# A decoder layer: quarters of the convolution's taps between attention steps, all x tiles at the start, and a reordered head

**Profile.** One profiled execution on the slowest core, in us unless ns is written; L12 is line 12 of the kernel. 1 busy time (PEld: TensorE's weight loads), 2 busy tenths in 40 slices (PEclk: granted clock), 3 DMA queues, 4 the chain that ended last, 5 costly groups with the idle time before them and its releaser, 6 DMA issues.

```text
span 2214.0 us, 34246 instructions; the slowest of 8 cores (2206.5 to 2214.0 us)
## 1 busy us (share of the span) xinstructions
PE 2020.7 (91%) x14196; PEld 1185.3 (54%) x14196; DVE 886.1 (40%) x1576; ACT 428.2 (19%) x755; POOL 89.0 (4%) x171
## 2 busy tenths in 40 slices
PE   1277998689899999999998999999999999999997
PEld 1244565556665666665445666544666654566643
DVE  1424899576647212214883111233111124311178
ACT  1312000245545111110564000000000000000012
POOL 1000000000000000000000000000000000000000
PEclk9998999799999999999999999999999999999999
DMA  9995844559952347339335645332475424453432
GB/s 184 206 192 102 131 69 75 83 105 171 171 106 64 58 81 134 73 58 209 146 121 114 129 119 153 77 68 53 89 134 98 77 39 76 77 95 67 88 113 114
DMA packets 36263, 238.95 MB, mean 108 GB/s; under 512 B 4904, under 2 KB 7464, under 8 KB 8496
## 3 DMA queue, kind: packets, MB, share of 16 engines
q0 software_dynamic: 24944, 171.60, 44.3%
q1 hardware_dynamic: 11168, 65.17, 9.1%
HBM read 388.02 MB, written 25.70 MB: 187 GB/s over the span
## 4 chain that ended last, share of the span: by engine, by line
PE 74%; DVE 13%; DMA 6%; issue 3%; ACT 3%; DVEq 0%; SPq 0%; ACTq 0%; POOLq 0%
PE quad L559 57%; PE quad L641 5%; DMA xs<-xin 5%; PE quad L740 4%; PE quad L823 4%; DVE Y L1172 2%; DVE tW L1357 1%; DMA ring<-wa 1%; PE quad L569 1%; DVE XR L1475 1%; ACT mergedT L1036 1%; DVE tmp L1466 1%; PE quad L696 1%; DVE stats L1096 1%; DVE Y L1337 1%
## 5 line engine op out<-in xcount | busy, mean ns | idle before, releaser
L559 PE MATMUL quad<-mergedT,ring 128*128 128x384 bf16 x4224 | 689.2, 326 | 7.4 <-ACT mergedT L1036 6.0
L559 PEld LDWEIGHTS quad<-mergedT,ring 128*128 128x128 bf16 x4224 | 413.6, 98 | 282.3 <-issue 10.0
L559 PE MATMUL quad<-uT,ring 128*128 128x384 bf16 x1536 | 252.1, 326 | 0.0
L559 PE MATMUL quad<-ring,hT 128*128 128x512 bf16 x1152 | 249.0, 379 | 0.0
L559 PEld LDWEIGHTS quad<-uT,ring 128*128 128x128 bf16 x1536 | 150.2, 98 | 99.6 <-issue 0.4
L641 PE MATMUL quad<-uT,ring 128*128 128x384 bf16 (+2 forms) x1152 | 194.8, 332 | 1.4 <-DMA ring<-w 1.4
L559 PEld LDWEIGHTS quad<-ring,hT 128*128 128x128 bf16 x1152 | 112.7, 98 | 135.7
L1436 DVE TENSOR_TENSOR hT<-quad,tA 128x384 bf16<-128x384 f32 x66 | 36.8, 558 | 305.9 <-PE quad L559 299.2
L641 PEld LDWEIGHTS quad<-uT,ring 128*128 128x128 bf16 x1152 | 113.1, 98 | 81.9 <-issue 4.2
L1436 DVE TENSOR_TENSOR hT<-quad,tB 128x384 bf16<-128x384 f32 x66 | 36.8, 558 | 298.4 <-PE quad L559 298.4
L1059 ACT ACTIVATE tA<-quad 128x384 f32<-128x384 f32 x66 | 32.5, 492 | 550.0 <-PE quad L559 550.0
(11 more groups left out here) (192 smaller groups left out, 1914.4 us busy)
## 6 DMA issues: line engine op xcount, KB each, us to landing
ring<-w POOLq DMA_DIRECT2D x76, 1024.0 KB, 10.3
ring<-wa POOLq DMA_DIRECT2D x48, 1024.0 KB, 16.1
ring<-wgt POOLq DMA_DIRECT2D x16, 1024.0 KB, 10.2
xs<-xin SPq DMA_DIRECT2D x10, 1024.0 KB, 14.7
XS<-xin SPq DMA_DIRECT2D x9, 1024.0 KB, 4.8
x1D<-XS SPq DMA_DIRECT2D x9, 1024.0 KB, 4.3
XR<-x1D SPq DMA_DIRECT2D x9, 1024.0 KB, 6.0
ring<-wbr POOLq DMA_DIRECT2D x8, 1024.0 KB, 8.6
```

Of the source, the lines that this page charges most:

```text
L559: ins = e.matmul(out, lhsT=lhsT, rhs=rhs, start=(i == 0), stop=(i == len(pairs) - 1))
```

**Old kernel.**

| what | before |
|---|---|
| measured time, median of 3 | 2220.97 us |
| time of the profiled execution | 2215.53 us |
| its span on the slowest core (core 1) | 2214.0 us |
| TensorE matmul busy | 2020.7 us (91%) |
| VectorE busy | 886.1 us (40%) |
| ScalarE busy | 428.2 us (19%) |
| chain that ended last | TensorE 74%, VectorE 13%, DMA 6% |

**Reference program.**

```python
mod = silu(c) @ w_ada + b_ada
sh1, sc1, g1, sh2, sc2, g2 = split(mod, 6)
u = layer_norm(x) * (1 + sc1) + sh1
q, k, v, glu_a, glu_b, gate_a, gate_b = split(u @ w_in)
q, k = rope(q, pos), rope(k, pos)
attn = banded_attention(q, k, v, sinks)            # window 128, 16 heads, 4 kv heads
glu = glu_a * sigmoid(glu_b)
conv = silu(layer_norm(causal_depthwise(glu)))     # 1024 channels, 31 taps
merged = sigmoid(gate_a) * (attn @ w_br_attn) + sigmoid(gate_b) * (conv @ w_br_conv)
x = layer_norm(ALPHA * x + g1 * (merged @ w_out))
u2 = layer_norm(x) * (1 + sc2) + sh2
h = silu(u2 @ w_ffn_gate) * (u2 @ w_ffn_up)
y = layer_norm(ALPHA * x + g2 * (h @ w_ffn_down))
```

**Change tried.**

1. All ten x tiles are transposed among the 16 first adaLN banks (before: seven there, three between GLU blocks). The loads of tiles 7 to 9 no longer wait for the last of those banks. Weights of GLU block 1 are moved ahead of the last two banks.
2. The modulation of the last tiles is done in pieces of one of the 16 k-chunks each; all three column chunks of GLU block 0 (before: two) are accumulated while the banks come in, in six PSUM banks, and the adaLN banks and transposes of that stage have two PSUM banks instead of four.
3. VectorE's 62 taps: 42 in GLU blocks 2 to 7, 10 behind k, 10 behind q (before 28, 15 and 19).
4. The two adaLN banks ahead of attention use two PSUM banks instead of one.
5. The diagonal matmuls go between attention steps in quarters of 8 taps (7 in the last) instead of halves, and a `row` block comes one adaLN bank later than before.
6. VectorE's sums of the convolution come at the end of a step and no longer ahead of its adaLN banks.
7. At the end of the FFN the last weight tile has a buffer of its own, and the split of the first tile's accumulation is dropped.

The core of the diff:

```diff
@@ -33,7 +33,7 @@
         out.append(("ada", k % 2, k // 2))
-        if k in (1, 3, 4, 6, 7, 9, 10):
+        if k in (1, 2, 3, 5, 6, 7, 9, 10, 11, 12):
             out.append(("T", t))
@@ -41,8 +41,7 @@
-    out = [("glu", 0, 0), ("glu", 0, 1), ("glu", 1, 0), ("glu", 1, 1), ("glu", 2, 0), ("T", 7), ("glu", 2, 1), ("T", 8), ("glu", 3, 0), ("T", 9), ("glu", 3, 1)]
-    return out + [("glu", i, 2) for i in range(4)] + [("glu", i, c) for i in range(4, 8) for c in range(3)]
+    return [("glu", i, c) for i in range(8) for c in range(3)]
@@ -58,27 +57,27 @@
             out.append(("ada", v, b))
-            if b > 1 and b % 2 == 0:
+            if b > 2 and b % 2 == 1:
                 out.append(("row", v, b // 2 - 1))
-        return out + [("row", v, 3)]
-    late = rows(2) + [("ada", v, b) for b in range(8) for v in (3, 4)] + rows(5)
-    conv = [("conv", i8, c, h) for i8 in CORD for c in range(3) for h in range(2)]
-    steps = [late[0:2], conv[0:2]]
-    late, conv = late[2:], conv[2:]
-    for n in (2, 2, 2, 2):
+        return out
+    late = rows(2) + [("ada", v, 0) for v in (3, 4)] + [("row", 2, 3)] + [("ada", v, b) for b in range(1, 8) for v in (3, 4)] + rows(5) + [("row", 5, 3)]
+    conv = [("conv", i8, c, h) for i8 in CORD for c in range(3) for h in range(4)]
+    steps = [late[0:2], conv[0:4]]
+    late, conv = late[2:], conv[4:]
+    for n in (4, 4, 4, 4):
         steps.append(conv[:n] + late[:2])
...
     for k in range(6):
-        steps[2 + k].append(("sq", k // 3, k % 3, 1))
+        steps[2 + k].append(("sq", k // 3, k % 3, 3))
     return steps
 PRE_A, PRE_B, *PIECES = pieces()
-SEQ = [tuple(a[0:2]) for step in [PRE_B] + PIECES for kind, *a in step if kind in ("conv", "sq") and a[2] == 1]
+SEQ = [tuple(a[0:2]) for step in [PRE_B] + PIECES for kind, *a in step if kind in ("conv", "sq") and a[2] == 3]
 FIRST = {c: [x for x in SEQ if x[1] == c][0] for c in range(3)}
@@ -103,7 +102,8 @@
     out = [("ada", v, b) for kind, v, b in [x for x in start_order() if x[0] == "ada"]]
-    out += [("glu", i) for i in range(1, 8)] + [("k",), ("v",)] + [("q", i) for i in range(4)]
+    out = out[:14] + [("glu", 1)] + out[14:]
+    out += [("glu", i) for i in range(2, 8)] + [("k",), ("v",)] + [("q", i) for i in range(4)]
     for step in [PRE_A, PRE_B] + PIECES:
...
@@ -407,15 +408,8 @@
                         wo_in[k].up(e.dma_start(out=woR[k][:], in_=wo[k]), "all")
-                if key == ("dl", 5):
-                    pool.wait_ge(pe_done, ("gu", 42, 0, 1))
-                    pool.wait_ge(pe_done, ("gu", 43, 0, 1))
-                    du_in.up(e.dma_start(out=duR[:], in_=w5[19]), "all")
-                    pool.wait_ge(pe_done, ("gu", 42, 1, 1))
-                    pool.wait_ge(pe_done, ("gu", 43, 1, 1))
-                    dv_in.up(e.dma_start(out=dvR[:], in_=w5[20]), "all")
                 load(*key)
-                if key == ("ada", 0, 6):
+                if key == ("ada", 0, 5):
                     g0_in.up(e.dma_start(out=g0R[:], in_=w1[0]), "all")
@@ -435,14 +429,19 @@
                     dx_in.up(e.dma_start(out=dxR[:], in_=w5[16]), "all")
+            pool.wait_ge(pe_done, ("gu", 42, 0, 1))
+            pool.wait_ge(pe_done, ("gu", 43, 0, 1))
+            du_in.up(e.dma_start(out=duR[:], in_=w5[19]), "all")
+            pool.wait_ge(pe_done, ("gu", 42, 1, 1))
+            pool.wait_ge(pe_done, ("gu", 43, 1, 1))
+            dv_in.up(e.dma_start(out=dvR[:], in_=w5[20]), "all")
+            dw_in.up(e.dma_start(out=dwR[:], in_=w5[21]), "all")
...
             for t in range(10):
-                if t == 7:
-                    sp.wait_ge(pe_done, ("ada", 1, 7))
                 if t >= 2:
...
@@ -597,34 +596,41 @@
-            early = [("glu", 0, c, w) for c in range(2) for w in (1, 0)]
-            def glu0(kcs):
+            early = [("glu", 0, c, w) for c in range(3) for w in (1, 0)]
+            def glu0(units, kcs):
...
                 rv = g0R[:].rearrange("p (k c) -> p k c", c=256)
-                for u in early:
-                    p = ps[bank[u]] if kcs[0] else ps[take(u, (4, 5, 6, 7))]
+                for u in units:
+                    p = ps[bank[u]] if kcs[0] else ps[take(u, (2, 3, 4, 5, 6, 7))]
                     lo, hi = GCH[u[2]]
                     for kc in kcs:
-                        pe.wait_ge(dve_done, ("u", 0, kc))
+                        pe.wait_ge(dve_done, ("u", u[2] // 2, kc))
                         ins = e.matmul(p[:, 0:hi - lo], lhsT=rv[:, kc, u[3] * 128:(u[3] + 1) * 128], rhs=uT[:, kc, lo:hi], start=(kc == 0), stop=(kc == 15))
...
-            nexts = 0
+            done, tiles = [0, 0], 0
+            def glu0_to(k, g):
+                while done[g] < k:
+                    glu0(early[0:4] if g == 0 else early[4:6], (2 * done[g], 2 * done[g] + 1))
+                    done[g] += 1
             for item in start_order():
                 if item[0] == "ada":
-                    ada_cols(item[1], item[2], (0, 1, 2, 3))
+                    ada_cols(item[1], item[2], (0, 1))
                     if item[1] == 0 and item[2] >= 6:
-                        while nexts < item[2]:
-                            glu0((2 * nexts, 2 * nexts + 1))
-                            nexts += 1
+                        glu0_to(item[2], 0)
+                        if tiles == 10:
+                            glu0_to(item[2], 1)
                 else:
-                    turn_x(item[1], (0, 1, 2, 3))
-            while nexts < 8:
-                glu0((2 * nexts, 2 * nexts + 1))
-                nexts += 1
+                    turn_x(item[1], (0, 1))
+                    tiles += 1
+            for g in range(2):
+                glu0_to(8, g)
...
@@ -733,10 +735,10 @@
                     p = ps[bank[u]]
-                pe.wait_ge(dve_done, ("diag", i8, h))
+                pe.wait_ge(dve_done, ("diag", i8, h // 2))
                 npc = 384 if c < 2 else 256
                 c0 = CH[c][0] - 126
-                for w in range(16 * h, 31 if h else 16):
+                for w in range(8 * h, min(31, 8 * h + 8)):
                     ins = e.matmul(p[:, 0:npc], lhsT=diag[:, w, :], rhs=gluT[:, i8, c0 + w:c0 + w + npc], start=(w == 0), stop=(w == 30),
...
@@ -916,30 +915,22 @@
                     t = item[1]
-                    if t < 6:
-                        z0(t + 1)
-                    turned0(t)
-            for kind, *a in glu_order():
-                if kind == "T":
-                    t = a[0]
                     if t < 9:
...
                     turned0(t)
-                    continue
+            for kind, *a in glu_order():
                 i8, c = a
...
                 if k == 0:
-                    act.wait_ge(dve_done, ("nmr", 6))
+                    act.wait_ge(dve_done, ("nmr", 9))
                 if k >= 2:
...
                 act_done.note(("sgt", k))
-                if (i8, c) == (1, 0):
-                    z0(7)
             act.wait_ge(const_in, "all")
...
@@ -1102,36 +1093,32 @@
-                if kc == 0:
-                    dve.wait_ge(act_done, ("free", ("T0", 8 if g else 6, 0)))
+                dve.wait_ge(act_done, ("free", ("T0", 9 if g else 6, 0)))
                 lo, hi = ((0, 896), (896, 1152))[g]
...
                 dve.step(e.tensor_scalar(out=x, in0=x, scalar1=mod1[:, 1, kc, 0:1], scalar2=mod1[:, 0, kc, 0:1], op0=ALU.mult, op1=ALU.add), ("u", g, kc))
-            def modulate_s():
-                dve.wait_ge(act_done, ("free", ("T0", 9, 0)))
-                v = uT[:, :, 1152:1280].rearrange("p k (t s) -> p k t s", s=16)
-                dve.step(e.tensor_tensor(out=v, in0=v, in1=mod1[:, 1, :, 1:17].unsqueeze(2).to_broadcast([128, 16, 8, 16]), op=ALU.mult))
-                dve.step(e.tensor_tensor(out=v, in0=v, in1=mod1[:, 0, :, 1:17].unsqueeze(2).to_broadcast([128, 16, 8, 16]), op=ALU.add), "us")
+                if g:
+                    v = uT[:, kc, 1152:1280].rearrange("p (t s) -> p t s", s=16)
+                    dve.go(e.tensor_tensor(out=v, in0=v, in1=mod1[:, 1, kc, 1:17].unsqueeze(1).to_broadcast([128, 8, 16]), op=ALU.mult))
+                    dve.step(e.tensor_tensor(out=v, in0=v, in1=mod1[:, 0, kc, 1:17].unsqueeze(1).to_broadcast([128, 8, 16]), op=ALU.add), ("u", g, kc))
             stat(0)
-            ready, turned = [], 0
+            known, turned, ready = 0, 0, [0, 0]
             for item in start_order():
...
                     if item[1] == 1:
-                        ready += [2 * item[2], 2 * item[2] + 1]
+                        known += 2
                 else:
                     t = item[1]
-                    if t < 6:
+                    if t < 9:
                         stat(t + 1)
...
                     turned = t + 1
-                if turned == 7:
-                    for kc in ready:
-                        modulate(0, kc)
-                    ready = []
+                for g in range(2):
+                    while turned >= (10 if g else 7) and ready[g] < known:
```

(81 more changed lines are left out.)

**Estimate beforehand.** TensorE was taken to bound the kernel, with the change acting where it is not busy. Start 12, taps 17 and attention 5 us sum to 34 us, from 2221 to 2187 us; the range is 2170 to 2208.

**Outcome.** The edit hardly moved the run time (-0.21%).

| | before | after |
|---|---|---|
| measured time, median | 2220.48 us | 2215.93 us |
| time of the profiled execution | 2215.53 us | 2213.41 us |
| its span on the slowest core | 2214.0 us (core 1) | 2211.9 us (core 7) |
| TensorE matmul busy | 2020.7 us | 2018.0 us |

The ratio to the kernel before is 0.9979, with a 95% interval of 0.9969 to 0.9988: faster by 0.2%, some 4.6 us, where 34 us were forecast. Some executions of most kernels here take 1 to 16% longer, at a lower granted clock on the cores of one die, and the ratios and traces are of the others.

A forecast was written before the change was run, and what follows sets the result against it.

The forecast's parts named there:

- The start: Up to q's end: x tiles ahead of the last banks, dense work from about 155 us instead of 143; 12 us net gain.
- The taps: Before attention: fourteen of VectorE's 62 taps move from k and q into the GLU blocks; 17 of 20 us return.
- the second PSUM bank for the adaLN pieces: Before attention: two banks alone would return nothing, since the scores need the same ropes.
- The rival that the prediction named for the slower side: Start and attention: tiles delay banks 18 us, two PSUM banks serialize evacuations, attention waits for loads; 2230 us, no separate chance.
- The third part: In attention, within the slower case of 2230 us: attention, begun earlier, waits for bank loads; no size of its own.
- Attention: Attention stage: later row blocks remove most of 3.7 us on `mod`, even quarters fill steps without taps; 5 us gain.
- The end: End of the kernel: it should not move; no gain or loss counted.

The follow-up runs named there:

- all costs taken out: Changed kernel with four start PSUM banks, tile 9 earlier, tables held, sums back, row blocks parted, FFN's old ring slot and split: 2188.05 us, 0.9873 of before.

**Why the prediction was wrong.**

The measured outcome is 2215.93 us against 2220.48 us, 4.6 us less instead of the forecast 34. The prediction named the gaining term and sized it well: the earlier taps gained 16.7 us. It mis-sized the start, with the wrong sign, and put at nothing two costs that the diff showed, the place of VectorE's sums and the end of the FFN. The start, attention, the gates and the end of the FFN gave back nearly all of the gain. The largest miss is the start: the last of the 1 MB weight tiles that the start waits for (the last adaLN bank) landed 27 us later, and the 5.5 MB of other loads that now came ahead of it account for that by estimate.

**The taps: right.** The forecast was that 17 of the 20 us of TensorE's idle time ahead of attention would return, since VectorE does more of its 62 taps in the GLU blocks. By the traces the time from the end of q to the first scores fell from 21.5 to 4.8 us. With the taps alone put back it was 20.6 us, and the kernel took 2229.86 us. The forecast also said that the second PSUM bank for the adaLN pieces gives nothing by itself; that kernel, which kept it, bears this out to within 1 us.

**The start: the step that failed.** The forecast was that three more x tiles, 3.15 MB at 228 GB/s, delay the last adaLN bank by 14 us, so that dense work begins at about 155 us, and that 12 us are won by the time q ends. The dense stretch came, but GLU block 1 began at 173.6 us, and q ended 4.5 us later than before. The last bank landed at 164.2 us instead of 137.0 us: 27 us later, not 14. The forecast priced only the three tiles. It missed that the rope tables and the identity (1.34 MB), which SyncE issues behind the last tile, and the weights of GLU block 1 (1.05 MB) also came ahead of the last bank. All of these together, 5.5 MB at the 193 GB/s of the first 140 us, make 28 to 29 us by estimate, about the delay that was measured. And it counted on work behind that landing being ready, while the order put the last tile behind 10 us of matmuls and its 11 us of modulation behind that.

Of these parts the order and the tables were tried. With the last tile transposed first, q ended 3.5 us earlier. With the tables held back as well it was another 7.5 us; that kernel ran on another chip, and 2.9 us of it were there before the hold changes anything, so the tables are worth about 4.6 us, an estimate. With four PSUM banks instead of two for the transposes and adaLN banks, without the other two edits, q ended 4.0 us earlier; on top of them, 1.0 us. With all three, on the other chip, q ended at 371.1 us, 7.5 us ahead of the trace of the kernel before. What the weights of GLU block 1 cost, where they were moved to, was not tried.

The rival that the prediction named for the slower side (tiles ahead of banks, two PSUM banks that serialize, attention waiting for loads) had part of it: the delay came mainly from the loads and the order, and less from the PSUM banks. The 74.8 us of waits that the trace puts down to the two PSUM banks were mostly time in which tiles and loads had not come either; with four PSUM banks 57.5 us of waits for those stood in their place. The third part, attention waiting for loads, does not show: the longest waits of attention are for VectorE and ScalarE.

**Attention: not the gain that was forecast.** The forecast was 5 us won by quarters and later row blocks. In the traces the stage took 242.3 us instead of 237.3 us. The listed change that went unpriced was that VectorE's sums come at the end of a step: there they stand between a step's values and the normalization that TensorE's next transposes wait for. That wait went from 4.0 us to 17.6 us. With the sums alone ahead of the step's row and adaLN work again, it was 3.7 us, attention took 236.4 us, and the kernel 2207.54 us. So the sums' place cost 5.9 us. What quarters and later rows are worth without it stays open: 1 us by that kernel, 4.4 us by the one with all costs taken out (232.9 us, with the last two row blocks parted as well), in a stage that differs by 4 us between kernels that do the same in it.

**The end: forecast not to move, and it did.** TensorE waited 3.83 us for the FFN's last weight tile, as the accumulation of the first tile was no longer split so that this weight is used last; the part took 97.5 us instead of 93.3 us. With the old ring slot and the split it took 93.4 us. The change also shortened what follows TensorE's last matmul, from 15.3 to 13.7 us, so its net cost there is 2.6 us. At the gates 2 us were lost. TensorE waited 5.4 us ahead of them for the last normalization, which stood behind the store of a row block; the first gate's matmuls then took 17.90 us where the kernel before took 15.76 us, and from 620 to 640 us the granted clock was 0.83 (1.00 before). In the kernel with all costs taken out, where the last two row blocks are parted, the wait was 1.45 us and the matmuls took 15.76 us again.

**The sum.** With the named costs taken out the kernel took 2188.05 us, 0.9873 of before (0.9853 to 0.9892). On the chip of that run the kernel before took 2215.62 us, so this is a gain of 27.6 us beside the forecast of 34; that 2188 lies next to the forecast of 2187 is in part luck. That kernel is not the change, but it shows that most of the forecast gain was there, and that the error was in what the other parts of the diff cost.

**What to carry to other kernels.**

Before a load is moved ahead, list everything that its queue and the other queues then issue ahead of the last transfer that work waits for; here 1.34 MB of tables that nobody needed for more than 100 us cost about 4.6 us by estimate. On an engine that runs in order, a chore belongs where nothing behind it is waited for: a 1.1 us pair of sums between a step's values and its normalization cost attention 5.9 us, and with the sums further ahead the wait was about that of the kernel before. Price every line of a list of changes, also those that look like tidying. And before stages of two traces are subtracted, look how far each execution lies from the median of its kernel; here it was 5 us for one and 2.5 us for the other, as much as some of the losses.

**What was not expected of the hardware.**

Averaged over the first 140 us the transfers' throughput was much the same in both orders: 193 GB/s with the change and 189 GB/s before, with the DMA engines busy nearly all the time (0.98 and 0.99). Within shorter stretches it depended on what was in flight. With the banks' queue almost alone (100 to 140 us before the change) it was 170 GB/s, with x tiles in flight beside it 219 and 228 GB/s (140 to 180 us), and the busy share was 1.01 to 1.06 in both. From 140 to 160 us, first with the tables in flight and then with them held back (the last three numbers are the granted clock, the DMA engines' busy share and GB/s):

```profile
140.00:160.00 20.00, 11.69 (x113) 7.62 (x112) 13.61 (x47) 1.02 (x1) 1.06 (x2) 0.83 1.02 190
140.00:160.00 20.00, 17.68 (x145) 10.28 (x143) 12.82 (x46) 0.00 (x0) 0.55 (x1) 0.83 0.99 168
```

So the busy share does not tell how many bytes move. Over the whole start the bytes account for the landing: without the tables' 1.34 MB the last bank took 7.0 us less from issue to landing, which is what these bytes take at 193 GB/s by estimate. And a wait that the profile puts down to a PSUM bank can hide a load that would not have come sooner.
